# Six rotating PSUM banks and one bank for the chunk steps of an mLSTM and RG-LRU decoder block

### Which function is being tuned?

```python
q, k, v = headwise(c, w_q), headwise(c, w_k) / 16, headwise(m_x, w_v)
# mlstm_chunkwise: scan over chunks of 128 tokens, state (C, n, m) for each head
s_qk = einsum("bhjd,bhsd->bhjs", q_, k_) * w                 # scores of the chunk
num = einsum("bhjs,bhse->bhje", s_qk, v_) + e_inter[..., None] * einsum("bhjd,bhde->bhje", q_, C)
den = sum(s_qk, axis=-1) + e_inter * einsum("bhjd,bhd->bhj", q_, n)
h = num / maximum(abs(den), exp(-m_j))[..., None]
C_new = decay[..., None, None] * C + einsum("bhs,bhsd,bhse->bhde", wg, k_, v_)
n_new = decay[..., None] * n + einsum("bhs,bhsd->bhd", wg, k_)
...
y = sigmoid(gate_r) * (y_r @ w_branch_r) + sigmoid(gate_m) * (y_m @ w_branch_m)
return x + rms_norm(y @ w_out, g_post)
```

### Which lines change?

The rotating set goes from five banks to six. The chunk steps, which had two banks in turn for scores and numerators, have one. In the list, the numerators of step s - 1 now come ahead of the scaling of the state for step s; then the first entry of the gap, the scores and state increment of step s, and the rest of the gap. The scores wait for all denominators of the step before instead of those of two steps before.

```diff
--- before.py
+++ after.py
@@ -190,10 +190,11 @@
     yield ("L0", t, h, 0)
     yield from gaps[5]
     for s in range(1, NSUB):
+        yield ("L2", t, h, s - 1)
         yield ("LC", t, h, s)
+        yield from gaps[5 + s][:1]
         yield ("L0", t, h, s)
-        yield ("L2", t, h, s - 1)
-        yield from gaps[5 + s]
+        yield from gaps[5 + s][1:]
     yield ("L2", t, h, 3)
     yield from gaps[9]
 
@@ -405,8 +406,8 @@
                          "p_scm", "p_rs", "p_rs2", "p_out")]
 
 
-    ROUND = (0, 1, 2, 3, 6)
-    BANK_L = (4, 7)
+    ROUND = (0, 1, 2, 3, 6, 7)
+    BANK_L = 4
     BANK_DC = 5
     groups = []
     for st, t, i, s in STEPS:
@@ -456,8 +457,8 @@
             groups.append((("bm", t, i), [(v_y2, 8 * t + i + 1)]))
         elif st == "WO":
             groups.append((("wo", t, i, s), [(v_ob, 8 * t + 2 * i + s + 1)]))
-    BANK = {key: ROUND[k % 5] for k, (key, _) in enumerate(groups)}
-    EMPTIED = {key: (groups[k - 5][1] if k >= 5 else []) for k, (key, _) in enumerate(groups)}
+    BANK = {key: ROUND[k % 6] for k, (key, _) in enumerate(groups)}
+    EMPTIED = {key: (groups[k - 6][1] if k >= 6 else []) for k, (key, _) in enumerate(groups)}
 
 
     def used_up(st, t, i, s):
@@ -657,9 +658,9 @@
                                   k == 0, k == KC - 1)
                 inst.then_inc(pe_mo, 1)
             elif st == "L0":
-                b = bank(BANK_L[s % 2])
-
-                q.wait_ge(v_den, 2 * (ns - 1))
+                b = bank(BANK_L)
+
+                q.wait_ge(v_den, 2 * ns)
                 q.wait_ge(a_q, 2 * g + 2)
                 for kc in range(2):
                     mm(b[:, 0:128], cbf[:, kc, tsl], qT[:, kc, tsl], kc == 0, kc == 1)
@@ -674,7 +675,7 @@
                 inst.then_inc(pe_dc, 1)
             elif st == "L2":
                 par = s % 2
-                Pv = bank(BANK_L[par])[:, 128:385]
+                Pv = bank(BANK_L)[:, 128:385]
 
                 q.wait_ge(v_sm, ns + 1)
                 q.wait_ge(v_C, 2 * ns + 1)
@@ -971,7 +972,7 @@
                 q.stt(Cst[:, hn_, :, 0:256], Cst[:, hc, :, 0:256], dsc(t, i, s),
                       bank(BANK_DC).rearrange("p (k e) -> p k e", k=2), ALU.mult, ALU.add).then_inc(v_C, 1)
             elif st == "L2":
-                Pv = bank(BANK_L[s % 2])[:, 128:385]
+                Pv = bank(BANK_L)[:, 128:385]
                 q.wait_ge(pe_p, ns + 1)
                 q.wait_ge(a_to, 2 * g + s // 2 + 1)
                 q.stt(to_[:, s, :], to_[:, s, :], 1.0, Pv[:, 0:256], ALU.add, ALU.mult).then_inc(v_hm, 1)
```

### What does the profiler show before the change?

The page is one execution under the profiler, slowest core; times in us unless marked ns, Lnnn a source line. Parts: engine busy times, 40 slices in busy tenths (PEclk is TensorE's granted clock), DMA queues, the critical chain, the costliest instruction groups (busy, mean ns, idle before and its releaser), DMA issues.

```text
span 1836.5 us, 27665 instructions; the slowest of 8 cores (1824.6 to 1836.5 us)
## 1 busy us (share of the span) xinstructions
PE 1575.4 (86%) x8659; PEld 814.9 (44%) x8800; DVE 1052.3 (57%) x2356; ACT 1036.0 (56%) x1715; POOL 479.4 (26%) x1066
## 2 busy tenths in 40 slices
PE   1888799987999789987899878998799888999895
PEld 0444354443555435544355444444455443554442
DVE  2366644667456666565656654666745666557733
ACT  2566745566456654576455765557645674466711
POOL 4333333332112330133310332113211233013102
PEclk9788899999999999999999999999899999999998
DMA  9965569774343544344443444445433354434544
GB/s 181 206 99 139 127 138 176 180 228 144 109 121 114 178 139 127 104 138 154 146 126 125 140 149 128 133 131 159 156 108 115 120 169 138 122 109 135 181 144 138
DMA packets 130633, 260.53 MB, mean 142 GB/s; under 512 B 16312, under 2 KB 16696, under 8 KB 130488
## 3 DMA queue, kind: packets, MB, share of 16 engines
q1 hardware_dynamic: 115784, 235.65, 41.1%
q0 software_dynamic: 14704, 23.09, 9.0%
HBM read 244.02 MB, written 37.75 MB: 153 GB/s over the span
## 4 chain that ended last, share of the span: by engine, by line
PE 60%; DVE 19%; ACT 9%; issue 7%; DMA 2%; POOL 2%; SPq 0%; DVEq 0%; POOLq 0%; ACTq 0%
PE ps L550 58%; DVE s_hh L77 3%; DVE s_obuf L74 2%; DVE s_epsv L74 2%; DVE s_Cst L74 2%; DVE s_a2s L66 2%; ACT L63 2%; DVE s_hh L74 1%; DMA wbf<-s_ring 1%; ACT s_a2s L63 1%; ACT s_xs L63 1%; POOL s_rs L66 1%; ACT s_wva L63 1%; DVE s_to_ L74 1%; ACT s_junk L63 1%
## 5 line engine op out<-in xcount | busy, mean ns | idle before, releaser
L550 PE MATMUL ps<-s_xnT,s_ring 128*128 128x512 bf16 x2984 | 702.6, 387 | 22.8 <-DVE s_rxb L80 9.1
L550 PEld LDWEIGHTS ps<-s_xnT,s_ring 128*128 128x128 bf16 x3072 | 302.2, 100 | 375.5 <-issue 50.4
L63 ACT ACTIVATE s_trm<-ps 128x512 f32<-128x512 f32 x128 | 74.6, 594 | 202.8 <-PE ps L550 202.8
L74 DVE SCALAR_TENSOR_TENSOR s_y<-s_trm,ps 128x512 f32<-128x512 f32 x128 | 88.1, 688 | 175.6 <-PE ps L550 174.9
L66 POOL TENSOR_TENSOR s_rs<-s_epsv,s_neghalf 128x4 f32<-128x4 f32 x32 | 32.7, 1021 | 566.9 <-DVE s_epsv L74 566.8
L63 ACT ACT_TABLE_LOAD x105 | 134.7, 1283 | 31.1 <-PE ps L550 28.5
L550 PE MATMUL ps<-s_ring,s_xnT 128*128 128x256 bf16 x1024 | 136.6, 292 | 9.8 <-DVE s_xnT L66 9.5
L63 ACT ACTIVATE s_hn<-s_to_,s_nmr,s_rs 128x256 bf16<-128x256 f32 x128 | 66.4, 589 | 137.3 <-DVE s_nmr L74 137.3
L550 PE MATMUL ps<-s_ring,s_yT 128*128 128x512 bf16 x512 | 131.4, 405 | 4.9 <-DMA s_ring<-wbf 3.2
L550 PE MATMUL ps<-s_yrT,s_ring 128*128 128x512 bf16 x483 | 114.6, 379 | 17.6 <-DVE s_yrT L74 16.1
L550 PEld LDWEIGHTS ps<-s_ring,s_xnT 128*128 128x128 bf16 x1024 | 106.1, 105 | 38.8 <-issue 14.3
(11 more groups left out here) (134 smaller groups left out, 2616.3 us busy)
## 6 DMA issues: line engine op xcount, KB each, us to landing
s_ring<-wbf SPq DMA_DIRECT2D x624, 256.0 KB, 3.0
s_xt<-x SPq DMA_DIRECT2D x63, 512.0 KB, 4.2
s_ring<-wbig POOLq DMA_DIRECT2D x80, 256.0 KB, 7.3
wbf<-s_ring SPq DMA_DIRECT2D x80, 256.0 KB, 6.3
out<-s_xt SPq DMA_DIRECT2D x32, 512.0 KB, 2.9
s_yT<-wqkv POOLq DMA_DIRECT2D x2, 512.0 KB, 27.9
s_obuf<-x SPq DMA_DIRECT2D x1, 512.0 KB, 20.0
s_wv<-wqkv POOLq DMA_DIRECT2D x1, 512.0 KB, 40.3
```

The lines of the kernel that those rows point to most:

```text
L63: return self.on(self.eng.activation(out, in_, func, **kw))
L74: return self.on(self.eng.scalar_tensor_tensor(out, a, s, b, op0, op1))
L550: return q.on(eng.matmul(out, lhsT, rhs, start=start, stop=stop))
```

### How long did it take before?

| what | before |
|---|---|
| time, median of 3 runs | 1840.33 us (1836.39 to 1922.0) |
| profiled execution, its time | 1838.05 us |
| span of its slowest core | 1836.5 us |
| TensorE busy | 1575.4 us (86%) |
| VectorE busy | 1052.3 us (57%) |
| ScalarE busy | 1036.0 us (56%) |
| chain that ended last | TensorE 60%, VectorE 19%, ScalarE 9%, issue 7% |
| output projection on TensorE | 512 matmuls, 131.4 us, so 2.05 us for each group of eight |

### Did it help?

New time over old: 1.0049, so close to no change.

The changed kernel took 1847.8 us (median of 7 runs, lowest 1843.81), the kernel before 1840.33 us (median of 7). The ratio is 1.0049, with a 95% interval of 1.0034 to 1.0064: a small but certain loss of about 8 to 9 us.

What follows compares the result with a forecast made beforehand. TensorE was taken to bound a tile's first two heads, with VectorE nearly unbroken in the last two. 8 + 4 + 17 us off and about 22 on turned 1840 into 1833 us, range 1814 to 1852 us.

Steps and rivals of the forecast that it cites:

- the sum: Whole kernel: 8 + 4 + 17 us off, about 22 us on, so 1840 becomes 1833 us.
- The first tile, whose gaps are empty, adds some 5 us: First tile, early gaps empty: numerators' waits directly behind their scores add some 5 us, part of the 22 us on.
- About half of the waits for denominators and state, 17 us, goes: Scores' waits for denominators (20.3 us) and state (13.6 us): the new order removes about half, 17 us.
- The third head's wait between scores and numerators: Third head: numerators await mask product and first state update, about 0.7 us; three steps in eight such heads make 17 us.
- TensorE bounds the first two heads of a tile: First two heads of a tile: TensorE is the bound, idling only 2.7 of 92.1 us.
- the 121 us of the last two heads: Last two heads of a tile: TensorE's idle time over seven such stretches, the most the change can touch there.
- The sixth bank brings 8 and 4 us: Sixth rotating bank: 8 us off the waits for copies of r_x, 4 us off those for the transposed x.
- VectorE, not TensorE, then sets when the next head's copies come: Next head's copies: VectorE sets their time, so the 22 us added are partly taken back; no size given.

### Why the prediction held in its range and failed in its direction

The change costs its 8 to 9 us in the first tile. With that tile left as before and everything else changed, the kernel took 0.9989 of the time before (interval 0.9976 to 1.0001), against 1.0049 for the change in all tiles. The first tile's early gaps hold no work of another tile, so nothing covers the handovers between the engines. With the old order the second scores of a head ran ahead of the first numerators, while VectorE and ScalarE worked on the first step. With the new order they stand behind these numerators and, with one bank, also behind their denominators. From the first scores to the second the four heads of the first tile took 1.9, 1.8, 4.0 and 3.0 us before, and 6.7, 5.7, 9.2 and 9.8 us after; the rest of their chunk steps took as long as before to within half a microsecond. The first tile went from 214.5 to 227.7 us, and with the new order alone to 224.5 us, so most of the loss is the order's. A middle tile stayed as it was (218.6 and 218.3 us), since shorter projections paid for longer chunk steps, and the last tile with the tail became 3.7 us shorter.

Point by point:

- The forecast said no change, 1833 us, 1814 to 1852 us; the kernel took 1847.8 us. That the change stays within 2% held, and so did the range; the sum pointed 7 us down where the measurement is 8 us up.
- "The first tile, whose gaps are empty, adds some 5 us" was mis-sized: it is 13.2 us by the traces, and some 11 us by the run that undoes it (1.0049 to 0.9989). What the forecast counted, the numerators' wait directly behind their scores at 0.7 us a step, is there with 0.51 us. What it put at nothing is the overlap of the first step with the second, whose loss costs 3.9 to 6.7 us a head; in the last two heads this holds a longer wait for ScalarE too. About 7 us of it come back, as the projections of the first tile became shorter.
- "About half of the waits for denominators and state, 17 us, goes" is the step that failed. They rose, from 20.3 to 40.6 us and from 13.6 to 26.1 us. The forecast took the numerators' coming first as a head start for the denominators. But with one bank the scores wait for the step just ahead instead of the one before that; in the fourth head the gap's first entry is one without a matmul, so nothing covers this wait (1.97 and 2.12 us); and the denominators come late, since VectorE serves `WM` ahead of them, for which it idles 1.86 us until ScalarE has its sum of squares, and a step later the scan of `GB` and the product of `WY` (1.26 and 1.39 us). With such entries put behind the numerators the kernel took 1838.89 us, 9 us less. Without the 17 us the forecast's own sum would have been 10 us up, close to the measured 8; that is in part luck, since the first tile was put too low.
- The third head's wait between scores and numerators was foreseen at 0.7 us a step, and is 0.51 us.
- "TensorE bounds the first two heads of a tile", from 2.7 us of idle time in 92.1 us, and the 121 us of the last two heads as the most that the change can touch, rest on a window that begins 31 us into the tile. In the whole first head TensorE of the kernel before idles 6.7 of 67.6 us (mean of six tiles), and the change shortened the projections of the first two heads by 2.2 us each.
- "The sixth bank brings 8 and 4 us" was about right: 15 us between five and six banks in the changed kernel (1863.35 and 1847.8 us, the first with a wide interval). The reason for its small worth was not foreseen, though. It shortens the projections of a middle tile's last two heads by 2.4 us each, and their chunk steps grow by 2.6 us, since TensorE then arrives earlier at transposes whose input ScalarE has not finished (waits of 54.8 us there with five banks, 78.6 us with six). With an output-projection group moved ahead of these transposes the sixth bank was worth some 25 us, by two executions.
- "VectorE, not TensorE, then sets when the next head's copies come": that part of the cost is given back held, for in a middle tile the chunk steps took 9.8 us more and the projections 10.1 us less. That VectorE is the reason is not shown. With the order alone the chunk steps took 3.8 us more and the projections 3.4 us less; the rest of the shorter projections came with the sixth bank.

By part, order alone cost 11 us, one bank for the chunk steps another 13 us, and the sixth bank took 15 us off; the last two rest on a wide interval (1.0098 to 1.0221 for the five-bank kernel). By place, from one profiled execution of each kernel, the first tile took 10.0 us more with the order, 4.3 us more with one bank, and 1.1 us less with the sixth. That the loss goes when the first tile is left as before is shown for the whole change and for the order, not for each bank alone.

The Trainium skill's page "Perfetto Trace Analysis", section "Optimization Strategy", says that the same gap repeating on an engine that should be saturated can mean too few buffers, PSUM among them. The traces agree in part: a further bank took the waits for r_x from 28 to 16, but most of what it freed was waited for elsewhere.

In both kernels the numerators wait not only for the masked scores, which they need, but also for VectorE's reading of the state's columns, which lie in the same bank and which they do not need. The Trainium skill's page "PSUM — Partial Sum Buffer", section "PSUM bank collisions raise a hardware error", says that two engines must not access one bank of the same partitions at the same time, even in different columns. No run here shows what happens without that wait, nor what it costs by itself. It is part of the 0.51 us: VectorE ends the mask product some 0.2 us and the column update some 0.06 us before the numerators start. It is the order that lays this wait bare, since the numerators now directly follow their scores; what the single bank adds is the scores' wait for the denominators of the step just ahead.

### What carries over to other kernels?

A steady-state order is tuned on the middle of a kernel; check it on the first round too, where the filler work is missing and every handover between engines lies bare. Cut both traces by place before reading sums of waits: here the waits grew by tens of us, mostly in the middle tiles, where shorter projections paid for them, while 13 us in one tile made the result. And when a buffer is added, ask which engine's queue the freed engine meets next; moving an already existing group of matmuls in front of that wait was worth more (1.4% on the kernel before) than the buffer.

### What did the runs show of the hardware that was not expected?

A wait can cost more than its length. Behind the 3.02 us wait for ScalarE, TensorE's granted clock in the windows of the changed kernel (1033.00 to 1037.70 us holds the wait, 1037.70 to 1041.30 us is what follows) was:

```profile
1033.00:1037.70 4.70, 1.34 (x14) 0.92 (x11) 1.46 (x5) 4.70 (x10) 0.56 (x1) 0.94 0.43 112
1037.70:1041.30 3.60, 3.56 (x17) 1.90 (x18) 1.23 (x1) 1.09 (x2) 0.00 (x0) 0.61 0.47 146
```

The mean of 0.61 is mostly the lower of the two levels, 1.2 GHz; the eight matmuls of the output projection took 2.87 us in it, 1.89 us a little later at the full clock. ScalarE was busy for the whole 4.70 us of the first window, so the wait was not for data from afar but for work in its queue. In the kernel before the wait at the same place was 1.25 us and no such fall followed it; in the fourth head of that tile a wait of 2.48 us was followed by a clock of 0.60 and by eight matmuls in 3.52 us. From the second tile on, over all 8 cores of the changed kernel, 83 waits ahead of these transposes took 2.9 us or more, and the clock in the 3.6 us behind them was 0.56 in the mean and at most 0.63. With an output-projection group moved ahead of the transposes there were 52 waits, of 1.1 to 1.4 us, and the clock behind them was 0.99 in the mean.

A tiny VectorE operation can take over 2 us: in the changed kernel the product that makes `s_epsv`, 128x4, ran as long as GpSimd's addition of 128x1024 that began beside it, and ended with it.

```profile
1054.82 2.33 DVE L74 SCALAR_TENSOR_TENSOR s_epsv<-s_epsv,s_mv 128x4 f32<-128x4 f32 x1
```

```profile
1054.78 2.35 POOL L66 TENSOR_TENSOR s_xt<-s_obuf,s_xt 128x1024 f32<-128x1024 f32 x1 [2.03 <-DVE s_obuf L74]
```

Both kernels have it (2.33 us in the trace before too). In each of the two traces 112 of the 256 such products, over the 8 cores, ran beside this addition; they took 1.98 to 2.35 us and ended within 0.03 us of it, while the other 144 took 0.16 to 0.17 us. That the one holds the other is read from these rows, and no run tested it.
